# Four buffers instead of two for the gathered index keys of the sample

### What is the reference?

```python
def dsa_select(q_idx, w_idx, k_idx, q_pos, top_k):
    s = jnp.einsum('bthd,bsd->bths', q_idx, k_idx, preferred_element_type=jnp.float32) * (IDX_DIM ** -0.5)
    score = jnp.einsum('bths,bth->bts', jax.nn.relu(s), w_idx.astype(jnp.float32))
    ...
    _, idx = lax.top_k(score, top_k)
...
def sample_attention(q, k_new, v_new, q_idx, w_idx, k_idx_new, pool_k, pool_v, pool_k_idx, page_table):
    DB, T = q.shape[:2]
    past = page_table.shape[1] * PAGE_SIZE
    k_idx_past = pool_k_idx[page_table].reshape(DB, past, IDX_DIM)
    k_idx_all = jnp.concatenate([k_idx_past, k_idx_new.astype(k_idx_past.dtype)], axis=1)
    ...
    idx, valid = dsa_select(q_idx, w_idx, k_idx_all, pos, top_k)
```

### What does the change do?

`kib` has four buffers: the two of before and the two normed blocks `h1` of stage 1. Chunks 2 and 3 go into the `h1` buffers; their gathers wait for the transposes of stage 1's last two blocks and are issued before the weight load of unit 3. The gathers of chunks 4 to 7 are issued behind the weight loads of units 4 to 7 instead of 6 to 9, and each waits for the copy of the chunk four before it instead of two.

```diff
     wbuf2 = [buf(172.5 + i * 4, 4 * KB) for i in range(3)]
-    kib = [gbc.bitcast(BF16)[:, i * 2048:(i + 1) * 2048] for i in range(2)]
+    NKI = 4
+    kib = [gbc.bitcast(BF16)[:, i * 2048:(i + 1) * 2048] for i in range(2)] + h1
...
-    in_ki = [sig("in_ki%d" % i, 16) for i in range(2)]
+    in_ki = [sig("in_ki%d" % i, 16) for i in range(NKI)]
...
         def gather_ki(ch):
 
-            if ch >= 2:
-                pool.wait_ge(smp_act.sem, smp_act.at(("kid", 2 * ch - 3)))
-            pool.indirect_dma_start(out=kib[ch % 2], out_offset=None, in_=pool_ki8,
-                                    in_offset=IOA(ap=idx8[:, ch:ch + 1], axis=0)).then_inc(in_ki[ch % 2].sem, in_ki[ch % 2].up(ch))
+            if ch in (2, 3):
+                pool.wait_ge(tr_pe.sem, tr_pe.at((1, NB - 4 + ch, 1)))
+            if ch >= NKI:
+                pool.wait_ge(smp_act.sem, smp_act.at(("kid", 2 * (ch - NKI) + 1)))
+            pool.indirect_dma_start(out=kib[ch % NKI], out_offset=None, in_=pool_ki8,
+                                    in_offset=IOA(ap=idx8[:, ch:ch + 1], axis=0)).then_inc(in_ki[ch % NKI].sem, in_ki[ch % NKI].up(ch))
...
+        gather_ki(2)
+        gather_ki(3)
         for n in range(3, len(units2)):
             load_w2(n)
-            if 2 <= n - 2 < 8:
-                gather_ki(n - 2)
+            if NKI <= n < 8:
+                gather_ki(n)
...
                 if c == 0:
-                    pe.wait_ge(in_ki[ch % 2].sem, in_ki[ch % 2].at(ch))
+                    pe.wait_ge(in_ki[ch % NKI].sem, in_ki[ch % NKI].at(ch))
...
                         ins = pe.transpose(out=psb[7][:, t2 * 128:(t2 + 1) * 128],
-                                           in_=kib[ch % 2][:, (8 * half + t2) * 128:(8 * half + t2 + 1) * 128], identity=ident)
+                                           in_=kib[ch % NKI][:, (8 * half + t2) * 128:(8 * half + t2 + 1) * 128], identity=ident)
```

### What does the profiler show before the change?

How to read it: one execution, slowest core, us unless ns; L and a number is a source line. 1 busy time by engine, 2 the same in 40 slices (tenths; PEclk the granted TensorE clock), 3 DMA queues, 4 the chain that set the end, 5 groups by cost and what they waited for, 6 DMA issues and landing times.

```text
span 1671.0 us, 29708 instructions; the slowest of 8 cores (1658.9 to 1671.0 us)
## 1 busy us (share of the span) xinstructions
PE 1535.6 (92%) x10786; PEld 755.1 (45%) x10786; DVE 866.4 (52%) x1472; ACT 765.3 (46%) x1160; POOL 157.2 (9%) x313
## 2 busy tenths in 40 slices
PE   4999998999988798898989889899899999999997
PEld 2666644444433343434435245454444444444443
DVE  3877710015778678586877979606611111111334
ACT  3766622100166787888989994373211101111112
POOL 1223221000010000000000000101011111100000
PEclk9999999999988999999999999999999999999999
DMA  8888536543213121112020112943156664343343
GB/s 204 277 252 257 162 68 98 89 72 53 40 33 64 20 39 20 39 20 39 10 46 5 20 20 42 167 128 88 23 104 127 124 117 83 66 74 57 152 160 118
DMA packets 41534, 149.30 MB, mean 89 GB/s; under 512 B 5657, under 2 KB 6188, under 8 KB 35119
## 3 DMA queue, kind: packets, MB, share of 16 engines
q0 software_dynamic: 28032, 89.68, 28.7%
q1 hardware_dynamic: 13362, 57.72, 10.6%
HBM read 192.97 MB, written 25.18 MB: 131 GB/s over the span
## 4 chain that ended last, share of the span: by engine, by line
PE 77%; DVE 7%; ACT 7%; issue 4%; DMA 3%; POOL 0%; DVEq 0%; ACTq 0%; POOLq 0%
PE psall L841 23%; PE psall L916 7%; PE psall L881 7%; PE psall L1121 7%; PE psall L705 7%; PE psall L1134 6%; DVE arena L1711 4%; PE psall L1061 3%; ACT arena L1249 3%; PE psall L987 3%; PE psall L1004 3%; PE psall L988 3%; PE psall L897 3%; ACT arena L1266 2%; DMA arena<-pool_ki,arena 2%
## 5 line engine op out<-in xcount | busy, mean ns | idle before, releaser
L841 PE MATMUL psall<-arena 128*128 128x512 bf16 x1824 | 444.8, 380 | 1.7 <-DVE arena L1485 1.2
L1711 DVE TENSOR_SCALAR_CACHE_REDUCE arena<-arena 128x512 uint8<-128x512 f32 (+7 forms) x128 | 334.3, 2611 | 14.2
L1249 ACT ACTIVATE arena<-psall 128x1024 bf16<-128x1024 f32 x288 | 284.1, 1026 | 57.6 <-PE psall L881 56.3
L916 PE MATMUL psall<-arena 128*128 128x512 bf16 x768 | 208.0, 384 | 1.9 <-ACT arena L1274 1.9
L881 PE MATMUL psall<-arena 128*128 128x512 bf16 x576 | 178.8, 396 | 29.9 <-ACT arena L1249 27.6
L1858 DVE TENSOR_TENSOR arena<-psall,arena 128x512 f32<-128x512 f32 x64 | 41.2, 686 | 280.8 <-PE psall L1122 280.8
L1266 ACT ACTIVATE arena<-psall 128x512 bf16<-128x512 f32 x288 | 169.5, 597 | 25.6 <-PE psall L988 9.3
L1354 ACT ACTIVATE arena<-psall 128x512 f32<-128x512 f32 x32 | 19.2, 599 | 304.9 <-PE psall L848 304.9
L841 PEld LDWEIGHTS psall<-arena 128*128 128x128 bf16 x1824 | 115.4, 97 | 94.5 <-issue 3.6
L705 PE MATMUL psall<-arena 128*128 128x512 bf16 x512 | 144.8, 383 | 10.7 <-ACT arena L1188 7.3
L848 PE MATMUL psall<-arena 128*128 128x1 bf16 x891 | 147.7, 166 | 0.0
(11 more groups left out here) (301 smaller groups left out, 1736.6 us busy)
## 6 DMA issues: line engine op xcount, KB each, us to landing
arena<-x_all SPq DMA_DIRECT2D x40, 1024.0 KB, 7.4
arena<-wfm POOLq DMA_DIRECT2D x80, 512.0 KB, 6.1
arena<-wout POOLq DMA_DIRECT2D x16, 512.0 KB, 6.7
y_own<-arena POOLq DMA_DIRECT2D x8, 1024.0 KB, 4.4
spill<-arena SPq DMA_DIRECT2D x24, 256.0 KB, 4.9
arena<-spill SPq DMA_DIRECT2D x3, 2048.0 KB, 17.6
knew<-arena POOLq DMA_DIRECT2D x32, 128.0 KB, 4.5
vnew<-arena POOLq DMA_DIRECT2D x32, 128.0 KB, 5.9
```

Of the source, the lines that this page charges most:

```text
L841: pe.matmul(ps[pa + hf][:, 0:512], lhsT=w3[:, c, :], rhs=hT3[:, c, hf * 512:(hf + 1) * 512], start=(c == 0), stop=(c == 15))
L916: pe.matmul(ps[banks[hf]][:, 0:512], lhsT=w3[:, c, :], rhs=hT3[:, c, hf * 512:(hf + 1) * 512], start=(c == 0), stop=(c == 15))
L1249: act.activation(out=Rb[n % 4], in_=psall[:, pa * 512:(pa + 2) * 512], func=AF.Relu).then_inc(idx_act.sem, idx_act.up(n))
L1711: v = done(dve.tensor_scalar(out=jnk3[:, 0:span], in0=accs[i % 2][:, 0:span], scalar1=TC[:, k:k + 1], scalar2=None, op0=ALU.is_ge, op1=ALU ...
```

### What were the times without the change?

| | before |
|---|---|
| time, median of 3 runs | 1671.88 us |
| fastest run | 1671.25 us |
| span of the profiled execution (slowest core) | 1671.0 us |
| spans of the eight cores | 1658.9 to 1671.0 us |
| TensorE busy | 1535.6 us, 92% of the span |
| VectorE busy | 866.4 us, 52% |
| ScalarE busy | 765.3 us, 46% |
| GpSimd busy | 157.2 us, 9% |
| share of TensorE in the chain that ended last | 77% |
| share of the key gathers in that chain | 2% |

### What was expected?

TensorE was taken as the limit between about 222 and 320 us and mostly to the end; 7.7 us of waits plus 4.9 us of lower clock, 12.6 us off 1671.9, gave 1659.3, taken as 1660 us, range 1655 to 1668.

### What happened to the run time?

Run time went down by 0.58%.

The changed kernel takes 1662.87 us (median of 4 runs, 1662.28 to 1663.62) against 1672.49 us of the kernel before in the same comparison: 9.6 us less, a ratio of 0.9942 with a 95% interval of 0.993 to 0.9954. It is faster, by 0.6%. One of the four runs of the kernel before was a slow one, 1798.8 us; the other three took 1671.25 to 1673.1 us, and against their median of 1671.88 us the gain is 9.0 us.

A forecast was written before the change was run, and what follows sets the result against it.

The forecast's parts named there:

- waits for the gathers: Between about 222 and 320 us: TensorE stands still in three waits, 7.7 us together, which the change removes.
- time at the lower clock: After each standstill TensorE works for a while at 1.2 instead of 2.4 GHz: 4.9 us more over three stretches.
- the dip ahead of them: Lower granted clock in 222 to 238 us, before the waits: has another cause and stays.
- The two terms: Between about 222 and 320 us: 7.7 us of waits plus 4.9 us of lower clock, 12.6 us off.
- the strongest way to a slower kernel: Earlier gathers share the queue with weight blocks; three units wait 5 us each and lose 1.8 us of clock: 1680 us.
- issuing the gathers two units sooner: Later gathers, after chunks 2 and 3, go out two units sooner, against a landing time of 9 to 10 us.
- simply starts earlier: What follows the stretch, to the end, is mostly bound by TensorE as well and starts earlier.
- The part held back: Later in the kernel: some of the 12.6 us may be absorbed where VectorE or ScalarE set the pace; hence 1660, not 1659.3.

### Why was the prediction right, and by how much it was off?

The main cause of the 9.6 us is that TensorE no longer waits for the gathered keys. The gathers were issued one unit, 8.2 us, ahead of their use and took 9.3 to 9.9 us; now they are issued two units sooner. The waits went from 3.6 to 8.1 us a core to none, and units 0 to 8, in which the keys are transposed, from 75.2 to 84.5 us to 71.1 us on each core. With four buffers but the old points of issue the waits were back, at 3.0 to 6.0 us a core, and these units took 74.6 to 80.9 us.

Point by point:

- That waits for the gathers, 7.7 us on core 7, are what holds TensorE up in units 0 to 8, and that they go: right. With the gathers of chunks 2 to 7 left out altogether these units took 71 us, what they take in the changed kernel.
- That each wait is followed by time at the lower clock, 4.9 us together on core 7: right there. The granted clock of the three stretches of 16 us with a wait went from 0.89, 0.89 and 0.92 to 1.00. The two terms, 12.6 us, stand against 84.1 - 71.1 = 13.0 us measured on core 7. It isn't so on every core: on cores 1 and 4, with 4.4 and 3.6 us of waits, the clock never dropped in these units, and they took 75.9 and 75.2 us. The same wait costs more where the clock falls behind it.
- That the dip ahead of them, a granted clock of 0.89 between 222 and 238 us on core 7, has another cause and stays: not so on core 7, where it was 1.00 in the changed kernel. The dip lay in stage 1 (the norms and the keys and values, ahead of the units), at 224 to 228 us, on three cores before and on five after, so it goes by the execution, and the sum didn't count it. Its cause is open.
- That the earlier gathers would probably not hold up the weight blocks, named as the strongest way to a slower kernel: right. The DMA share reached 0.94 in one stretch of 16 us, and TensorE waited for no weight block.
- That issuing the gathers two units sooner suffices: right, and more than is needed. Issued one unit sooner, they brought the same 71 us and no wait.
- That everything behind "simply starts earlier", and that the gain of the slowest core is the gain of the kernel: this step was off, by 3 us, and it is where 12.6 differs from 9.6. The part held back was put down to VectorE or ScalarE; that isn't what the traces show. The attention stage itself became longer on most cores, stage 1 took longer in that execution, and another core became the slowest.

The attention stage (the prompts' attention, behind the projections) does the same work in more than one length. Before, three of eight cores took 660.5 to 660.7 us and the others 664.2 to 667.8; in the changed kernel all eight take 666.4 to 669.6. Core 0 before and core 0 after (us, busy times of PE, PEld, DVE, ACT and POOL, granted clock, DMA share, GB/s):

```profile
449.30:1109.70 660.40, 589.46 (x4190) 275.15 (x4191) 486.97 (x760) 518.10 (x700) 23.77 (x39) 0.97 0.24 46
...
442.30:1110.70 668.40, 594.18 (x4190) 276.02 (x4191) 487.43 (x761) 518.68 (x700) 23.88 (x39) 0.96 0.24 45
```

TensorE was busy 4.7 us longer and stood still 3.3 us longer. Much of it goes with the lower clock: summed over pieces of 10 us, core 0 before lost 22.1 us to it and core 0 after 27.2 us. The next stage gives a little of that back: on the three cores with the short attention stage the gMLP stage took 83.4 us, on the others 82. Core 7 had a long stage before as well, so it lost only 1.5 us there (666.9 to 668.4), and came out 11.2 us better. But the kernel ends with its slowest core, which now is core 4, with the longest stage 1 of the eight, 233.0 us, and 669.3 us of attention. Stage 1 took 229.3 to 231.2 us in the changed kernel with 6.8 us of extra matmuls far behind it, so the 2.3 us by which it was longer look like scatter between executions.

Averaged over the cores, the profiled executions differ by less than the kernel's time does: 1663.7 us before, 1660.6 after. The units gave 8.3 us on the mean (79.4 to 71.1) and the gMLP stage 0.5, the attention stage took 4.3 back (664.4 to 668.6) and stage 1 1.4. The change mostly drew the cores together: core 7 gained 11.2 us, cores 2, 3 and 6 gained 4.7 to 7.0, and the other four nothing (from 0.3 gained to 2.3 lost).

Why the long form of the attention stage became the rule is shown in part. Neither the traffic of the gathers nor the two more buffers do it: with six gathers left out it took 666.3 to 669.6 us, and with four buffers and the old points of issue, 660.6 us on two cores. Nor is it bound to steady units: with 1.7 us of extra matmuls ahead of it one core had 660.5 us again. That supports the reading that the length depends on where in the course of the clock's changes the stage begins, and that waits of differing lengths scattered this start over the cores. The traces of all eight kernels, 64 attention stages, bear it out further. The stage took 660.5 to 660.7 us exactly where its first stretch at the lower clock began 12.15 to 12.26 us after its start, on five cores, or 8.96 us after, on one. With that stretch at 11.7 to 12.1 us it took 666.3 to 666.6, at 12.7 us 664.0 to 667.3, and at 9.01 us already 667.0. So less than 0.1 us in that place, 12.07 against 12.15 and 8.96 against 9.01, goes with 6 us of the stage. Extra matmuls of 6.8 and of 2.6 us brought none in the traces, the 2.6 us against what was expected, and why the 24 cores of the three kernels with steady units and no extra matmuls all missed that place is open. The Trainium skill, page "TensorE: Matmul & The Clock Gate", section "What's actually happening", says that the window over which the chip watches TensorE is free-running and doesn't reset when a kernel starts, so that the point where the clock changes differs from run to run; the trace agrees as far as it goes, as the first stretch at the lower clock began 11.1 to 13.9 us into the stage on the eight cores of one execution.

### What carries over to other kernels?

A prefetch that is issued when the unit ahead of its use begins has exactly one unit to land; compare that length with the time from issue to landing (8.2 against 9.3 us here), and look for what releases the instruction ahead of the prefetch in the same queue, as more buffers alone left the waits in place. Count a TensorE wait with the time at the lower clock that may follow it, 4.9 us on 7.7 on core 7 here and nothing on two other cores. And in a kernel of many cores don't take the gain of the slowest core for the kernel's: read the stage lengths of all cores, since the next core may be only 5 us behind.

### What did the hardware show that was not expected?

The same attention stage, with no change in its instructions, took 660.5 to 669.6 us, and its length went with the place of its first stretch at the lower clock. That is 9 us, as much as the whole change gained.

On the two chips of the experiments there were stretches with a third clock. Core 1 of the kernel with gathers one unit sooner, in the gMLP stage and beyond:

```profile
1130.00:1160.00 30.00, 30.00 (x133) 13.29 (x132) 14.21 (x21) 8.71 (x20) 3.40 (x6) 0.81 0.22 36
...
1200.00:1240.00 40.00, 40.00 (x220) 17.83 (x219) 10.47 (x17) 4.54 (x7) 4.22 (x8) 0.81 0.30 53
1240.00:1280.00 40.00, 40.00 (x220) 17.73 (x218) 6.45 (x10) 3.26 (x6) 4.78 (x9) 0.81 0.54 101
1280.00:1320.00 40.00, 40.00 (x260) 18.96 (x259) 5.16 (x8) 4.34 (x8) 4.79 (x9) 0.98 0.71 128
```

TensorE is busy nearly all of the time and still gets 0.81 of the full clock, until somewhere after 1280 us; it costs 26.7 us. On the eight cores of the profile after there was no such stretch. On the chips of the experiments two kernels with steady units had one on 62 of 64 cores, by their spans, and the kernel before on 34 of 112. Whether steady units bring it on isn't shown, and the changed kernel itself wasn't run there, so its gain is shown for its own comparison only. The Trainium skill, page "TensorE: Matmul & The Clock Gate", section "Seeing it yourself", tells of a peak-current limit that takes a whole die to 13/16 of the clock once three of its cores run dense matmuls. The level agrees, 13/16 being 0.81. The reach doesn't: with the attention delayed by 1.7 us, cores 0 and 1 had 0.81 from about 236 us on, and cores 2 and 3 of the same die had 1.00 in those units.
